# The last pair of experts and the final norm: roots on VectorE, tiles spread between the last steps, finer weight waits, shared rows stored without order

### What is the reference?

```python
def rms_norm(x, g):
    y = xf * lax.rsqrt(jnp.mean(xf * xf, axis=-1, keepdims=True) + EPS) * g
# in trunk_layer
    x = x + g2 * grouped_moe(h2, w_router, b_router, w_gate, w_up, w_down)
# in grouped_moe, each token by two of 16 experts
    hid = silu(x @ w_gate) * (x @ w_up) * combine
    out = hid @ w_down
# the output, 1152 rows of 1024
y_prompt = rms_norm(xc, final_norm)
y_sample = rms_norm(xs, final_norm)
```

### Which lines change?

- The root of the final norm of the nine tiles is computed on VectorE alone: a first guess from the exponent bits by an integer shift and subtraction, then four Newton steps, in place of ScalarE's square root and one step.
- In expert 15 each of the steps 0 to 2 now has three squares ahead of its sigmoid on ScalarE, and, behind its multiplies on VectorE, the root of those three tiles and one or two tiles' scaling; five tiles are scaled after step 3. Before, six squares, two roots and three scalings stood between the two last experts' steps, ahead of the eviction of expert 14.
- The two last gathered tiles are normed together: one square root for both after both squares, with the table of roots loaded ahead by an activation of one column; the norm of the first no longer stands ahead of the last eviction.
- Rows that stand in both last lists are found right after routing (a 128x128 matmul, a compare, a reduction and three small steps on VectorE); in the second to last list they are sent to padding rows of y_all, which gets 128 more. The two last scatters then need no order.
- The wait of the down weights' loads: where the pair ahead has no rest rows (pair 7), each half waits only for its own expert's down product.

```diff
 BIG = 3e38
+HALF_EXPONENT = 1597463007.0
 C_QA, C_KA, C_VA = 0, AW, 2 * AW
...
         ids_f, row_flag, row_gate = ar.take([LISTS]), ar.take([LISTS]), ar.take([LISTS])
-        row_ids = ar.take([TILES]).bitcast(U32)
+        row_ids = ar.take([TILES + 1]).bitcast(U32)
+        LAST_IDS = (TILES, NE - 1)
         over_info = ar.take([2, 2])
...
         fs = ar.take([4, NT + 3])
+        same, same_ids, to_pad, spare = ar.take([P]), ar.take([1]), ar.take([1]), ar.take([1])
         expert_at = ar.take([NE]).bitcast(I32)
...
         sums_in = [sem(f"sums_in{n}") for n in range(ZS)]
-        z_sq, z_mean, z_guess, z_out, y_stored, last_stored = (sem(n) for n in ("z_squares", "z_mean", "z_guess", "z_out", "y_stored", "last_rows_stored"))
-        last_in = [sem(f"last_rows_in{n}") for n in range(3)]
+        diag_rdy, same_mm, same_rdy = sem("last_ids_ready"), sem("last_ids_spread"), sem("shared_rows_found")
+        z_sq, z_out, y_stored, last_stored = (sem(n) for n in ("z_squares", "z_out", "y_stored", "last_rows_stored"))
+        last_in = [sem(f"last_rows_in{n}") for n in range(2)]
         l_sum, l_sq, l_mean, l_guess, l_out = (sem(n) for n in ("last_sum", "last_squares", "last_mean", "last_guess", "last_out"))
...
                     if m:
-                        sp.wait_ge(y_mm, FIRST_Y[m])
                         for odd in range(2):
+                            sp.wait_ge(y_mm, FIRST_Y[m] if HAS_REST[m - 1] else FIRST_Y[m - 1] + 1 + odd)
                             load_down(sp, w_of[odd], at[odd], d_ld[odd])
...
                 pool.wait_ge(y_stored, 16 * NT)
-                for n, q in enumerate((NY - 2, NY - 1)):
+                for n, col in enumerate(LAST_IDS):
                     pool.wait_ge(l_out, n + 1)
-                    if n:
-                        pool.wait_ge(last_stored, 16 * n)
-                    pool.indirect_dma_start(y_all, bass.IndirectOffsetOnAxis(row_ids[:, y_list(q):y_list(q) + 1], 0), xs[n], None).then_inc(last_stored, 16)
+                    pool.indirect_dma_start(y_all, bass.IndirectOffsetOnAxis(row_ids[:, col:col + 1], 0), xs[n], None).then_inc(last_stored, 16)
                 pool.wait_ge(last_stored, 32)
...
 
+                pe.wait_ge(diag_rdy, 1)
+                nc.tensor.matmul(bank(1)[:, 0:P], ones, same, start=True, stop=True).then_inc(same_mm, 1)
+
                 def turn_x(n):
...
                         pe.wait_ge(rest_cp, 1)
+                        pe.wait_ge(same_rdy, 1)
                     gate_up(2 * m)
...
 
-                def roots(b, turn):
-                    act.wait_ge(z_mean, ZS * turn + b + 1)
-                    nc.scalar.activation(fs[:, 2, 3 * b:3 * b + 3], fs[:, 0, 3 * b:3 * b + 3], ACT.Sqrt).then_inc(z_guess, 1)
-
                 def sigmoids(e):
                     for f in range(KF):
-                        if e == NE - 1 and f == 1:
-                            for t in range(6, NT):
+                        if e == NE - 1 and f < 3:
+                            for t in range(3 * f, 3 * f + 3):
                                 square(t, 0)
-                        if e == NE - 1 and f == 2:
-                            roots(2, 0)
                         j = KF * e + f
...
                         copy_x(FIRST_X[m + 1])
-                    else:
-                        for t in range(6):
-                            square(t, 0)
-                        roots(0, 0)
-                        roots(1, 0)
                     sigmoids(2 * m + 1)
...
                                 copy_x(n)
+                act.wait_ge(z_sq, NT)
+                nc.scalar.activation(spare, ident[:, 0:1], ACT.Sqrt)
                 for n in range(2):
...
                         act.wait_ge(l_sum, 1)
-                    act.wait_ge(z_sq, NT)
-                    if n:
                         act.wait_ge(l_sq, n)
                     nc.scalar.activation(sq_out, xs[n], ACT.Square, accum_out=fs[:, 0, c]).then_inc(l_sq, 1)
-                    act.wait_ge(l_mean, n + 1)
-                    nc.scalar.activation(fs[:, 2, c], fs[:, 0, c], ACT.Sqrt).then_inc(l_guess, 1)
+                act.wait_ge(l_mean, 1)
+                nc.scalar.activation(fs[:, 2, NT:NT + 2], fs[:, 0, NT:NT + 2], ACT.Sqrt).then_inc(l_guess, 1)
                 used = over_count(act)
...
                         square(t, 1)
-                    for b in range(ZS):
-                        roots(b, 1)
 
...
                 v.tensor_copy(row_ids[:, 0:LISTS], ids_f).then_inc(info_cp, 1)
+                v.tensor_scalar(same, ident, ids_f[:, NE - 1:NE], None, ALU.mult).then_inc(diag_rdy, 1)
                 st.add(v.tensor_copy(row_gate, lists[:, 1, :]))
...
                 v.tensor_copy(row_ids[0:EXTRA, LISTS:TILES], ps[0:EXTRA, REST:REST + PAIRS]).then_inc(rest_cp, 1)
+                dve.wait_ge(same_mm, 1)
+                st.link(v.tensor_tensor(same, bank(1)[:, 0:P], bc(ids_f[:, NE - 2:NE - 1], (P, P)), ALU.is_equal))
+                st.link(v.tensor_reduce(same_ids, same, AX.X, ALU.max))
+                st.link(v.scalar_tensor_tensor(out=same_ids, in0=ids_f[:, NE - 2:NE - 1], scalar=float(TOK), in1=same_ids, op0=ALU.is_ge, op1=ALU.max))
+                st.link(v.scalar_tensor_tensor(out=to_pad, in0=pad_id[:, 0:1], scalar=float(P), in1=ids_f[:, NE - 2:NE - 1], op0=ALU.add, op1=ALU.subtract))
+                st.link(v.scalar_tensor_tensor(out=same_ids, in0=to_pad, scalar=same_ids, in1=ids_f[:, NE - 2:NE - 1], op0=ALU.mult, op1=ALU.add))
+                v.tensor_copy(row_ids[:, TILES:TILES + 1], same_ids).then_inc(same_rdy, 1)
                 for n, oh in enumerate((oh1, oh2)):
...
                     c = slice(3 * b, 3 * b + 3)
+                    ms, y, t = fs[:, 0, c], fs[:, 2, c], fs[:, 3, c]
                     dve.wait_ge(z_sq, NT * turn + 3 * b + 3)
-                    v.tensor_scalar(fs[:, 0, c], fs[:, 0, c], 1.0 / D, EPS, ALU.mult, ALU.add).then_inc(z_mean, 1)
-                    dve.wait_ge(z_guess, ZS * turn + b + 1)
-                    newton(st, fs[:, 2, c], fs[:, 3, c], fs[:, 0, c])
+                    st.link(v.tensor_scalar(ms, ms, 1.0 / D, EPS, ALU.mult, ALU.add))
+                    st.link(v.tensor_scalar(t.bitcast(I32), ms.bitcast(I32), 1, None, ALU.arith_shift_right))
+                    st.link(v.tensor_scalar(y.bitcast(I32), t.bitcast(I32), -1.0, HALF_EXPONENT, ALU.mult, ALU.add))
+                    for _ in range(4):
+                        st.link(v.tensor_tensor(t, y, y, ALU.mult))
+                        st.link(v.scalar_tensor_tensor(out=t, in0=t, scalar=-0.5, in1=ms, op0=ALU.mult, op1=ALU.mult))
+                        st.link(v.scalar_tensor_tensor(out=y, in0=t, scalar=1.5, in1=y, op0=ALU.add, op1=ALU.mult))
 
...
                     v.scalar_tensor_tensor(out=z[t], in0=z[t], scalar=fs[:, 2, t:t + 1], in1=fn, op0=ALU.mult, op1=ALU.mult).then_inc(z_out, 1)
-
-                def finish(n):
-                    c = slice(NT + n, NT + n + 1)
-                    dve.wait_ge(l_sq, n + 1)
-                    v.tensor_scalar(fs[:, 0, c], fs[:, 0, c], 1.0 / D, EPS, ALU.mult, ALU.add).then_inc(l_mean, 1)
-                    dve.wait_ge(l_guess, n + 1)
-                    newton(st, fs[:, 2, c], fs[:, 3, c], fs[:, 0, c])
-                    v.scalar_tensor_tensor(out=xs[n], in0=xs[n], scalar=fs[:, 2, c], in1=fn, op0=ALU.mult, op1=ALU.mult).then_inc(l_out, 1)
 
...
                         if e == NE - 1:
-                            if f == 1:
-                                inverse(2, 0)
-                            for t in ((3, 4), (5,), (6, 7), (8,))[f]:
+                            if f < 3:
+                                inverse(f, 0)
+                            for t in ((0,), (1, 2), (3,), (4, 5, 6, 7, 8))[f]:
                                 normed(t)
...
                     silu(2 * m)
-                    if m == PAIRS - 1:
-                        inverse(0, 0)
-                        inverse(1, 0)
-                        for t in range(3):
-                            normed(t)
                     outputs(FIRST_Y[m])
                     silu(2 * m + 1)
-                    if m == PAIRS - 1:
-                        finish(0)
                     outputs(FIRST_Y[m] + 1)
...
                 v.tensor_tensor(xs[1], xs[1], yo[1], ALU.add).then_inc(l_sum, 1)
-                finish(1)
+                c = slice(NT, NT + 2)
+                dve.wait_ge(l_sq, 2)
+                v.tensor_scalar(fs[:, 0, c], fs[:, 0, c], 1.0 / D, EPS, ALU.mult, ALU.add).then_inc(l_mean, 1)
+                dve.wait_ge(l_guess, 1)
+                newton(st, fs[:, 2, c], fs[:, 3, c], fs[:, 0, c])
+                for n in range(2):
+                    v.scalar_tensor_tensor(out=xs[n], in0=xs[n], scalar=fs[:, 2, NT + n:NT + n + 1], in1=fn, op0=ALU.mult, op1=ALU.mult).then_inc(l_out, 1)
                 used = over_count(dve)
...
     }
```

(2 more changed lines are left out.)

### What did one profiled run look like?

How to read it: one execution, slowest core, us unless ns; L and a number is a source line. 1 busy time by engine, 2 the same in 40 slices (tenths; PEclk the granted TensorE clock), 3 DMA queues, 4 the chain that set the end, 5 groups by cost and what they waited for, 6 DMA issues and landing times. The chain is left out here.

```text
span 1429.7 us, 16478 instructions
## 1 busy us (share of the span) xinstructions
PE 1279.9 (90%) x6480; PEld 893.2 (62%) x6480; DVE 500.8 (35%) x1340; ACT 301.4 (21%) x702; POOL 140.8 (10%) x122
## 2 busy tenths in 40 slices
PE   2899999999998999988589996399999999999963
PEld 2445445544576777888445554387878787786852
DVE  2311273111113667679533334612121222212234
ACT  5300000032101555546511111010000110000141
POOL 0100000000002010012000000150211112112001
PEclk9999999999999899978799997599999999999986
DMA  9697331110315020042342222766957779778874
GB/s 332 217 255 195 103 117 45 45 43 2 81 44 72 7 45 1 13 128 76 142 125 79 77 71 103 299 218 189 308 192 251 257 231 325 223 259 284 290 286 149
DMA packets 130827, 220.92 MB, mean 155 GB/s; under 512 B 41189, under 2 KB 60517, under 8 KB 130599
## 3 DMA queue, kind: packets, MB, share of 16 engines
q1 hardware_dynamic: 118059, 187.84, 39.9%
q0 software_dynamic: 9440, 31.92, 8.1%
q10 hardware_dynamic: 3248, 0.08, 0.1%
HBM read 190.43 MB, written 32.48 MB: 156 GB/s over the span
## 5 line engine op out<-in xcount | busy, mean ns | idle before, releaser
L1732 PE MATMUL ps<-sb 128*128 128x192 f32 (+2 forms) x2048 | 294.0, 305 | 13.4 <-DVE sb L2136 13.4
L1732 PEld LDWEIGHTS ps<-sb 128*128 128x128 f32 x2048 | 291.1, 192 | 19.0 <-DVE sb L2136 13.6
L586 PE MATMUL ps<-sb 128*128 128x512 f32 (+1 forms) x576 | 190.2, 490 | 3.7 <-PEq L260 3.7
L589 PE MATMUL ps<-sb 128*128 128x384 f32 (+1 forms) x576 | 175.3, 463 | 0.0
L586 PEld LDWEIGHTS ps<-sb 128*128 128x128 f32 x576 | 94.6, 191 | 101.6 <-issue 98.7
L589 PEld LDWEIGHTS ps<-sb 128*128 128x128 f32 x576 | 108.0, 189 | 67.9 <-DVE sb L660 2.6
L1662 PE MATMUL ps<-sb 128*128 128x512 f32 x288 | 133.9, 620 | 0.0
L1750 PE MATMUL ps<-sb 128*128 128x512 f32 x256 | 112.6, 593 | 0.2 <-DMA sb<-in_w_down 0.2
L2133 DVE TENSOR_TENSOR sb<-ps,sb 128x192 f32<-128x192 f32 (+2 forms) x64 | 21.1, 329 | 244.4 <-ACT sb L1874 244.3
L1662 PEld LDWEIGHTS ps<-sb 128*128 128x128 f32 x288 | 56.4, 201 | 65.5 <-issue 65.5
L1575 POOL DMA_INDIRECT moe_sum<-sb x27 | 47.2, 1748 | 368.0 <-DVE sb L2157 307.4
(11 more groups left out here) (318 smaller groups left out, 1322.7 us busy)
## 6 DMA issues: line engine op xcount, KB each, us to landing
sb<-in_w_gate SPq DMA_DIRECT2D x16, 2048.0 KB, 8.5
sb<-in_w_up SPq DMA_DIRECT2D x16, 2048.0 KB, 15.4
sb<-in_w_down SPq DMA_DIRECT2D x32, 1024.0 KB, 11.1
sb<-in_w_ada SPq DMA_DIRECT2D x12, 2048.0 KB, 18.2
sb<-in_w_in SPq DMA_DIRECT2D x7, 1536.0 KB, 6.6
sb<-in_x_all SPq DMA_DIRECT2D x18, 512.0 KB, 7.2
h_rows<-sb POOLq DMA_DIRECT2D x12, 512.0 KB, 5.2
sb<-r_rows SPq DMA_DIRECT2D x18, 256.0 KB, 3.2
```

The lines of the kernel that those rows point to most:

```text
L586: last = nc.tensor.matmul(bank(i % U_BANKS)[0:m, 0:tn], w[:, k, b * m:(b + 1) * m], hT[:, k, t0:t0 + tn], start=(k == 0), stop=(k == KD - 1))
L589: last = nc.tensor.matmul(bank(i % U_BANKS)[:, 0:m], hT[:, k, t0:t0 + P], w[:, k, 0:m], start=(k == 0), stop=(k == KD - 1))
L1732: last = nc.tensor.matmul(bank(f % 2)[:, n * CAP:n * CAP + cap], gate_w(w_of[odd], n, k, f), xT[:, k, odd * CAP:odd * CAP + cap], start=(k ...
```

### How long did it take before?

| | |
|---|---|
| time, median of 3 runs | 1432.43 us (1432.32 to 1433.03) |
| the profiled execution's own time | 1431.38 us |
| its span in the trace | 1429.7 us |
| TensorE busy (matmuls) | 1279.9 us, 90% |
| VectorE busy | 500.8 us, 35% |
| ScalarE busy | 301.4 us, 21% |
| GpSimd busy | 140.8 us, 10% |
| mean granted TensorE clock | 0.936 of full |

### What happened to the run time?

Faster: a run takes 0.8% less time than it did.

The changed kernel takes 1421.2 us (median of 4 runs, 1420.63 to 1421.58) beside 1432.73 us for the kernel before on the same chip: a ratio of 0.992, 95% interval 0.9908 to 0.9931, 11.5 us less. The two profiled executions took 1431.38 and 1420.63 us and differ by 10.8 us.

What follows compares the result with a forecast made beforehand. The prediction took VectorE's program order in the last expert as the limit: 1432.4 - 12.7 (earlier last sum) + 1.2 (longer tail) = 1420.9 us, with some contention 1421.3 us, range 1417.5 to 1426.0.

Steps and rivals of the forecast that it cites:

- TensorE's standstill: Last expert: TensorE stands still 13.4 us until VectorE frees a bank; after the change it waits only a few us.
- VectorE's program from the last expert's first multiplies to the last sum: Last expert: VectorE's operations add 24.8 us from 1376.5, so the last sum starts at 1401.3 us, 12.7 earlier.
- The tail: Kernel's end: grows by one scaling, 1.2 us, because both last tiles are scaled behind one root.
- contention: Stores against the indirect add: some contention, raising the forecast from 1420.9 to 1421.3 us.
- The terms counted as zero: Search for shared rows, some 2 us on VectorE before the first expert, and finer weight waits: nothing for either.
- The other side: Indirect add among the stores lands three times as late (30 us); kernel about 1437 us; chance of slower 0.03.

### Why was the prediction right?

- **The main cause: the order of VectorE's and ScalarE's instructions around the last expert.** Before, six squares on ScalarE, two roots and three scalings stood between the last two experts' steps, ahead of the eviction of expert 14 (VectorE taking its results out of TensorE's banks). That eviction ended at 1390.0 us of the span, and TensorE stood still for 13.4 us until VectorE freed a bank. Spread between the last expert's steps, the same work lets expert 14 be evicted by 1371.9, leaves TensorE waits of 0.4 and 2.4 us, and the last sum starts at 1401.0 us in place of 1414.0. The kernel before with this order alone took 1423.4 us beside 1434.2, 9.7 of the 11.0 us by its trace (counted from the start of the last expert's matmuls to the end of the span); the changed kernel with those squares, roots and scalings put back ahead of the eviction took 1431.3 us, 9.4 of them lost. Each way the rest of the change is worth 1.3 to 1.6 us by the traces.
- **One link the prediction did not name.** It gave TensorE's standstill as the price of the late eviction. In the trace of the kernel before, the wait that ended last was another:

```profile
1388.55 1.41 DVE L2157 SCALAR_TENSOR_TENSOR sb<-ps,sb 128x512 f32<-128x512 f32 x2
...
1390.82 2.47 POOL L1575 DMA_INDIRECT moe_sum<-sb  x1 [39.78 <-DVE sb L2157]
...
1400.87 7.03 PE L1750 MATMUL ps<-sb 128*128 128x512 f32 x16
...
1406.53 1.06 ACT L1916 ACTIVATE sb<-sb 128x1024 f32<-128x1024 f32 x1 [5.19 <-DMA sb<-moe_sum,sb]
...
1407.71 0.15 DVE L2121 TENSOR_SCALAR sb<-sb 128x1 f32<-128x1 f32 x1 [4.53 <-ACT sb L1916]
...
1412.53 1.41 DVE L2157 SCALAR_TENSOR_TENSOR sb<-ps,sb 128x512 f32<-128x512 f32 x2
```

The late eviction put off the add of expert 14's rows (1390.82), the add put off the gather (1400.81), and VectorE waited 4.53 us for the square of the first gathered tile, whose norm stood ahead of the last eviction (1412.53). TensorE's down product was done at 1407.9, 4.6 us before that. So the bank alone would have put the last sum at about 1409.4 (an estimate: 1407.9 and the 1.5 us from the last eviction's start to the sum); to reach 1401.0 both the standstill and the late add had to go, and the order removes both.

- **What limits it now: VectorE's program from the last expert's first multiplies to the last sum.** The prediction added its operations: three roots, nine scalings, three more pairs of multiplies, a gate row and an eviction, and set the last sum to 1401.3 us; it was 1401.0, with the roots at 9.15 us (9.0 predicted), the scalings at 10.8 (11.1) and the multiplies at 1.6 (1.9). With eight Newton steps in place of four, 36 more operations on that chain, which at 0.2 us each are 7.1 us, the end came 6.9 us later by the trace, while the first gathered tile lay ready for 15 us, the second for 11, and the last sum waited for no data. There was no slack in it to take anything up.
- **Moving ScalarE's squares is not the whole of it.** With six squares ahead of the last expert's first sigmoid again, and VectorE's order kept, the end came 4.0 us later, as much as the sigmoid did (4.2); with VectorE's order undone as well it was 9.4. VectorE's half was not undone alone, so what each is worth by itself is not shown.
- **Roots on VectorE are the smaller part.** With the roots back on ScalarE in the new order the end came 1.2 us later by its trace (1424.5 us beside 1434.2 for the kernel before; the interval of the times is too wide to show it alone). A root of 15 dependent operations takes 2.96 us on VectorE (predicted 3.0) and is slower than the way by ScalarE, which takes 1.7 to 1.8 us from VectorE's first operation to the scaling; what it brings is that the sigmoids have no table loads of 1.28 us ahead of them. The Trainium skill, page "ScalarE: Activation LUTs", section "What ACT_TABLE_LOAD costs", gives 1283 ns for the load, which the traces show to the ns, and another 1380 ns of drain for every switch. No run here shows that drain: with the roots back on ScalarE the load at 1386.37 starts 0.01 us after the sigmoid of 1386.08 ended, and the sigmoid behind the load of 1384.78 starts 0.02 us after that load. An estimate by the page's 2.66 us for a switch would have the second sigmoid, which has two switches ahead of it, some 2.8 us later than it came.
- **The tail was mis-sized.** The prediction gave it 1.2 us for a second scaling behind the shared root. From the start of the last sum to that of the last scatter it grew from 5.20 to 7.32 us, 2.1: the second tile is ready 0.4 us after the first scatter's issue began, and GpSimd is busy with that issue for 1.24 us and starts the second 0.30 behind it. What the prediction set aside for contention (0.4) and a last sum 0.3 earlier than reckoned made up for most of it; that 1421.3 us came so near to the 1421.2 measured is partly luck.
- **The joint norm of the last tiles gave back what it took.** Between the kernel with the order alone and the one with the roots on ScalarE in an otherwise changed kernel lie the joint norm, the scatters without order and the finer weight waits. The last sum starts 34.30 - 31.89 = 2.4 us sooner after the last expert's start, the way from there to the last scatter is 7.31 - 5.22 = 2.1 us longer, and the ends differ by 0.15, which is not resolved. The scatters without order are what keeps this from being a loss: with the second scatter of the changed kernel waiting again for the first to land, the end came 2.7 us later. In the kernel before that order cost nothing, since the first scatter was issued 7 us ahead of the second.
- **The landing of a scatter** was 3.6 us from the start of its issue in the changed kernel with the second scatter waiting for it. The Trainium skill, page "DMA: Bandwidth & Descriptors", section "Anatomy of one DMA — SWDGE (gpsimd) path", fits 2.0 us and 436 KB per us to transfers issued by GpSimd; an estimate from that page for these 512 KB is 3.2 us, and the trace is a little above it.
- **The terms counted as zero were near zero.** The search for shared rows ends at 919.5 us and the first expert's matmuls start at 933.7, 933.4 before; whether the 0.3 us are the search's is not shown. Expert 14's down product waited 0.19 us for its weights before and 0.16 after, though their loads were issued 5.4 us earlier. The prediction's reason, transfers that are close together already, fits: from 1348 to 1371 us the DMA engines are busy all the time in both traces (a share of 1.04, then 1.03). The finer waits were not taken out alone.
- **The other side did not come.** The prediction's way to a slower kernel was an indirect add that lands three times as late among the stores. From its issue to the issue of the gather behind it took 7.5 us, less than the 10.0 before, and the last sum did not wait for the gather (its tiles were there 7.9 and 4.6 us earlier). In all six kernels that issue the add early, ahead of most stores, this took 6.9 to 7.5 us, and 10.0 in the two that issue it late; that the stores are the reason was not tested. With the squares, roots and scalings put back ahead of expert 14's eviction, the add (9.2 us) and the gather (8.4 us) were on the chain that ended last: they are hidden only because expert 14 is evicted early.

### What carries over to other kernels?

When an engine that frees a bank for TensorE also has side work, put the side work behind the freeing instruction, in pieces about as long as TensorE's next step (here a root with one or two scalings, 4.2 and 5.6 us, against steps of 3.6 to 3.8, which left waits of 0.4 and 2.4), and move the side work's producer on the other engines by the same cut; the reordering alone was worth 9.7 of 11.0 us here. Look also for transfers that hang on that instruction: here the add of expert 14's rows. Then add up the limiting engine's own program to the end: that sum held to 0.3 us, and a dose on it (more Newton steps) moved the end nearly one for one (6.9 of 7.1 us). Merging two final steps into one brought nothing measurable here, and would have cost time had the last two transfers been kept in order, so count the issue time of the second behind the first.

### What was not expected of the hardware?

TensorE ran the second half of the last expert's gate and up products at a lower granted clock where it had stood still before. In the kernel before, stretches of busy time by engine (x instructions), granted clock, DMA share and rate:

```profile
1370.00:1377.30 7.30, 7.30 (x65) 7.11 (x63) 0.17 (x1) 4.32 (x7) 0.00 (x0) 1.00 1.02 406
1377.30:1390.70 13.40, 0.01 (x1) 0.00 (x0) 8.39 (x18) 10.61 (x19) 0.00 (x0) 0.59 0.36 143
1390.70:1401.00 10.30, 10.28 (x65) 10.28 (x66) 7.85 (x14) 1.77 (x3) 2.66 (x2) 0.70 0.77 225
```

The clock was full (2.4 GHz) for the first 64 matmuls; in the 10.3 us behind the wait its mean was 0.70, a mix of the two levels (1.2 and 2.4 GHz), and the same number of matmuls took 3.0 us more. In the changed kernel, behind a wait of 0.37 us, half as many took 3.84 at the full clock. The cost lay off the path in the kernel before: the down product was done at 1407.9 us, and the last eviction, held up by the norm of the first gathered tile, began at 1412.5. With shorter waits it did not always come: 32 matmuls behind a wait of 2.21 us took 5.47 us (a mean clock of 0.69) in the kernel before with the order alone, and 3.84 (1.00) in the changed kernel with the roots back on ScalarE. Nor does it follow the length of the wait: 64 matmuls took 8.90 us (0.82) behind 12.78 us in the changed kernel with the squares, roots and scalings put back ahead of expert 14's eviction, and 10.03 us (0.72) behind 3.47 us with ScalarE's squares alone put back. What decides between them is left open.
